# Moving layer 1's attention-gate modulation from layer 1's front into layer 0's front

**Profiler page.** One profiled execution on the slowest core, in us unless ns is written; L12 is line 12 of the kernel. 1 busy time (PEld: TensorE's weight loads), 2 busy tenths in 40 slices (PEclk: granted clock), 3 DMA queues, 4 the chain that ended last, 5 costly groups with the idle time before them and its releaser, 6 DMA issues.

```text
span 2677.8 us, 21617 instructions
## 1 busy us (share of the span) xinstructions
PE 1447.2 (54%) x6918; PEld 668.2 (25%) x6918; DVE 1525.3 (57%) x4024; ACT 360.1 (13%) x730; POOL 1484.9 (55%) x1546
## 2 busy tenths in 40 slices
PE   7997754545473755345433545459766537234433
PEld 3565310123221432012010112215433214001000
DVE  1446778666653464755566653433677646456742
ACT  1511210122201110110001101202112011000100
POOL 0005667665566465766676666530566665566664
PEclk9998876676786877667666776678867768666566
DMA  9848999997899899999999999898998999998997
GB/s 369 300 171 301 400 408 378 367 340 284 303 374 386 303 363 364 364 357 381 345 373 343 392 409 353 302 353 317 364 365 308 367 404 374 349 372 333 370 394 294
DMA packets 286799, 936.90 MB, mean 350 GB/s; under 512 B 27728, under 2 KB 28512, under 8 KB 286432
## 3 DMA queue, kind: packets, MB, share of 16 engines
q0 software_dynamic: 221184, 805.40, 78.8%
q1 hardware_dynamic: 64704, 129.78, 13.2%
q10 hardware_dynamic: 800, 0.34, 0.0%
HBM read 934.36 MB, written 1.05 MB: 349 GB/s over the span
## 4 chain that ended last, share of the span: by engine, by line
another core or an unknown queue 34%; PE 22%; DVE 19%; issue 13%; DMA 5%; POOL 4%; ACT 3%; SPq 1%; POOLq 0%; DVEq 0%; ACTq 0%
DVE RING L945 8%; PE wk L1823 4%; PE acc L1537 4%; POOL RING L864 3%; PE wk L1783 3%; PE wk L1612 2%; PE wk L1798 2%; DMA RING<-in_p_v,IDV 2%; PE wk L1522 1%; DVE TI L933 1%; DVE H L945 1%; PE wk L1568 1%; DMA H<-in_p_u,IDX 1%; DVE WR L945 1%
## 5 line engine op out<-in xcount | busy, mean ns | idle before, releaser
L864 POOL DMA_INDIRECT RING<-in_p_u,IDX x576 | 558.2, 969 | 521.1 <-DVE IDX L1264 190.0
L945 DVE SCALAR_TENSOR_TENSOR RING<-RING,acc 128x1024 f32<-128x1024 f32 x576 | 677.7, 1217 | 107.1 <-DMA RING<-in_p_u,IDX 34.2
L1537 PE MATMUL acc<-RING,ST 128*32 128x512 f32 x2020 | 500.2, 833 | 358.5 <-issue 171.9
L864 POOL DMA_INDIRECT RING<-in_p_v,IDV x505 | 484.9, 960 | 306.1 <-issue 134.3
L1537 PEld LDWEIGHTS acc<-RING,ST 128*32 128x32 f32 x2020 | 98.6, 137 | 593.5 <-issue 523.7
L1855 PE MATMUL wk<-SELW,WE 128*128 128x512 f32 x96 | 82.7, 951 | 255.7 <-DVE WE L970 155.9
L864 POOL DMA_INDIRECT H<-in_p_u,IDX x82 | 79.2, 966 | 142.0 <-DVE IDX L1264 94.3
L1537 PE MATMUL acc<-X,ST 128*32 128x512 f32 x304 | 117.1, 821 | 71.3 <-issue 53.6
L1537 PE MATMUL acc<-WR,ST 128*32 128x512 f32 x428 | 136.1, 798 | 2.6 <-DMA BC<-in_p_v,IDV 2.2
L864 POOL DMA_INDIRECT WR<-in_p_v,IDV x107 | 103.6, 968 | 46.1 <-issue 28.4
L945 DVE SCALAR_TENSOR_TENSOR H<-H,acc 128x1024 f32<-128x1024 f32 x82 | 99.9, 1218 | 29.2 <-DMA H<-in_p_u,IDX 28.2
(11 more groups left out here) (269 smaller groups left out, 2618.5 us busy)
## 6 DMA issues: line engine op xcount, KB each, us to landing
RING<-in_ada_w SPq DMA_DIRECT2D x28, 1024.0 KB, 14.3
WR<-in_ada_w SPq DMA_DIRECT2D x19, 1024.0 KB
WR<-in_p_w_q SPq DMA_DIRECT2D x18, 1024.0 KB
RING<-in_p_w_q SPq DMA_DIRECT2D x10, 1024.0 KB, 6.6
RING<-in_p_u,IDX POOLq DMA_INDIRECT x576
WR<-in_e_w_in SPq DMA_DIRECT2D x8, 1024.0 KB
WR<-in_o_w_in SPq DMA_DIRECT2D x8, 1024.0 KB
RING<-in_p_v,IDV POOLq DMA_INDIRECT x505
```

The lines of the kernel that those rows point to most:

```text
L864: pool.indirect_dma_start(out=row_at(row), out_offset=None, in_=tables[kind], in_offset=bass.IndirectOffsetOnAxis(ap=rows, axis=0)).then_i ...
L945: nc.vector.scalar_tensor_tensor(out=row_at(row), in0=row_at(row), scalar=1.0, in1=acc[:, 1, :], op0=ALU.mult, op1=ALU.mult, accum_out=A[: ...
L1537: ins = nc.tensor.matmul(acc[32 * g:32 * g + 32, 0, hf * 512:hf * 512 + 512], ST[:, c % 2, s, :], row_at(rows[g][0])[:, hf * 512:hf * 512 ...
```

**Starting point.**

| | before |
|---|---|
| time, median of 3 runs | 2654.46 us (2646.69 to 2659.05) |
| the profiled execution's own time | 2679.64 us |
| its span | 2677.8 us |
| mean granted TensorE clock | 0.73 |
| TensorE matmul busy | 1447.2 us (54%) |
| VectorE busy | 1525.3 us (57%) |
| ScalarE busy | 360.1 us (13%) |
| GpSimd busy | 1484.9 us (55%) |
| DMA | 936.90 MB, mean 350 GB/s |

**Task.**

```python
silu_c = jax.nn.silu(c)
for i in range(DEPTH):                       # DEPTH = 2
    mod = silu_c @ ada_w[i] + ada_b[i]       # (1024) @ (1024, 6144)
    sh1, sc1, g1, sh2, sc2, g2 = jnp.split(mod[:, None, :], 6, axis=-1)
    h_lat = modulate(rmsnorm(x, norm1_g[i]), sh1, sc1)
    ...                                      # even_mixer / odd_mixer: attention, then @ w_out
    x = x + g1 * y_lat
    h2 = modulate(rmsnorm(x, norm2_g[i]), sh2, sc2)
    ...
    out = peer(tokens, p_w_q[i], p_keys1[i], p_keys2[i], p_u[i], p_v[i])   # 128 gathered rows of u and of v per token
    x = x + g2 * out[:B * S].reshape(B, S, D)
return rmsnorm(x, final_g)
```

**Change tried.** Layer 1's `ada` pair 4, 5 is taken out of layer 1's front, split into two single items, and put into layer 0's front: the first ahead of the context attention, the second after its unit 0, with their turns and bias additions around units 0 to 3 and layer 0's own pair 8, 9 one unit later. The gate's spreading moves to step 120 of layer 0's gather stage. In layer 1's front the pair 6, 7 takes the place of the pair 4, 5, and the output projection waits for one half's turn before each half of its weights, instead of for both at its start.

```diff
@@ -169,9 +169,10 @@
     s += [("in", 0, 0, ctx), ("adaT", 0, 4, 2), ("adaD", 0, 4, 2), ("ada", 0, 6, 2)]
     s += [("poolA", CTX, 0), ("poolA", CTX, 1), ("tqk", 0, 2, "k"), ("tqk", 0, 3, "k"), ("poolA", CTX, 2), ("poolA", CTX, 3)]
     s += [("in", 0, 1, (2,)), ("rope", 0, 2, "q", 0), ("rope", 0, 2, "q", 1), ("in", 0, 1, (3,)), ("adaT", 0, 6, 2), ("adaD", 0, 6, 2)]
-    s += [("poolB", CTX, 0), ("poolB", CTX, 1), ("poolB", CTX, 2), ("poolB", CTX, 3), ("tqk", 0, 2, "q")]
-    s += att_close(0, CTX, 0, 6 * len(first), {0: [("rope", 0, 3, "q", 0)], 1: [("rope", 0, 3, "q", 1), ("ada", 0, 8, 2)], 2: [("tqk", 0, 3, "q")],
-                                               3: [("adaT", 0, 8, 2)], 4: [("adaD", 0, 8, 2)], 5: [("bc", 0, CTX, G1), ("ada", 1, 0, 2)],
+    s += [("poolB", CTX, 0), ("poolB", CTX, 1), ("poolB", CTX, 2), ("poolB", CTX, 3), ("tqk", 0, 2, "q"), ("ada", 1, 4, 1)]
+    s += att_close(0, CTX, 0, 6 * len(first), {0: [("rope", 0, 3, "q", 0), ("ada", 1, 5, 1), ("adaT", 1, 4, 1)],
+                                               1: [("rope", 0, 3, "q", 1), ("adaD", 1, 4, 1)],
+                                               2: [("tqk", 0, 3, "q"), ("adaT", 1, 5, 1), ("ada", 0, 8, 2)], 3: [("adaD", 1, 5, 1), ("adaT", 0, 8, 2)], 4: [("adaD", 0, 8, 2)], 5: [("bc", 0, CTX, G1), ("ada", 1, 0, 2)],
                                                7: [("adaT", 1, 0, 2)], 8: [("adaD", 1, 0, 2)]})
     s += [("out", 0, first, 0), ("outD", 0, first, 0), ("out", 0, first, 1), ("ada", 0, 10, 2), ("outD", 0, first, 1), *[("normA", 0, 2, t) for t in first],
           *[("normB", 0, 2, t) for t in first], ("adaT", 0, 10, 2), ("ada", 1, 2, 1), ("adaD", 0, 10, 2),
@@ -265,6 +266,7 @@
     put(f, 111, ("rope", 1, 0, "qk", 2))
     put(f, 113, ("tqk", 1, 0, "q"), ("tqk", 1, 0, "k"))
     att_wide(f, 1, PART, 114, 0, 8)
+    put(f, 120, ("bc", 1, LAT, G1))
     put(f, 127, ("mask", 1))
     return f
 
@@ -274,9 +276,8 @@
     first = (0,) if ALONE[1] else lat
     s = [("normA", 1, 1, 1), ("mask", 0), ("normB", 1, 1, 1), ("hT", 1, 1, second),
          ("in", 1, 2, second), ("rope", 1, 1, "k", 1), ("rope", 1, 1, "k", 2), ("tqk", 1, 1, "k")]
-    s += [("restA", 0), ("restM", 0), ("restE", 0), ("restA", 1), ("restM", 1), ("inV",), ("restB", 0), ("restE", 1), ("ada", 1, 4, 2),
-          ("restS", 0), ("restB", 1), ("restS", 1), ("restC", 0), ("restY", 0), ("restC", 1), ("adaT", 1, 4, 2), ("restT", 0), ("adaD", 1, 4, 2),
-          ("ada", 1, 6, 2), ("restY", 1), ("restT", 1), ("bc", 1, LAT, G1)]
+    s += [("restA", 0), ("restM", 0), ("restE", 0), ("restA", 1), ("restM", 1), ("inV",), ("restB", 0), ("restE", 1), ("ada", 1, 6, 2),
+          ("restS", 0), ("restB", 1), ("restS", 1), ("restC", 0), ("restY", 0), ("restC", 1), ("restT", 0), ("restY", 1), ("restT", 1)]
     s += [("out", 1, first, 0), ("adaT", 1, 6, 2), ("outD", 1, first, 0), ("out", 1, first, 1), ("adaD", 1, 6, 2), ("outD", 1, first, 1),
           ("normA", 1, 2, 0), ("ada", 1, 8, 2), ("normB", 1, 2, 0), ("hT", 1, 2, first), ("adaT", 1, 8, 2), ("adaD", 1, 8, 2)]
     return s + first_choice(1, first, [("ada", 1, 10, 2), ("adaT", 1, 10, 2)])
@@ -735,8 +736,6 @@
 
         def attended(l, st, tiles):
 
-            if (l, tiles) == (1, (0,)):
-                return "restT", 1
             return "attC", l, st, max(i for i, (tt, _) in enumerate(units(l)) if 2 * st + tt in tiles)
 
         def score_of(l, tile, h):
@@ -1772,11 +1771,14 @@
                 elif kind == "out":
                     _, l, tiles, b = s
                     st = tiles[0] // 2
-                    pe.wait_ge(*evac(attended(l, st, tiles)))
+                    if (l, tiles) != (1, (0,)):
+                        pe.wait_ge(*evac(attended(l, st, tiles)))
                     if l == 0:
                         pe.wait_ge(*evac(("poolB", st, 3)))
                     begin(s)
                     for jh in range(2):
+                        if (l, tiles) == (1, (0,)):
+                            pe.wait_ge(*evac(("restT", jh)))
                         w = weights(s + (jh,))
                         for a, tile in enumerate(tiles):
                             for jj in range(4):
```

**Predicted.** Layer 1's front was taken as bound by TensorE, without a gap, with DMA saturated close behind at 386 GB/s. From 2654.5 us, 6 saved and 2 lost gave 2650.5 us; it predicted 2650 us, range 2639 to 2664 us.

**Effect.** About level: a run takes 0.46% more time than it did.

| | before | after |
|---|---|---|
| median | 2659.4 us (2644.35 to 2672.22, 21 runs) | 2671.94 us (2661.5 to 2683.22, 21 runs) |
| the profiled execution's own time | 2679.64 us | 2667.99 us |
| its span | 2677.8 us | 2666.2 us |
| mean granted TensorE clock | 0.73 | 0.739 |
| TensorE matmul busy | 1447.2 us | 1451.6 us |

The ratio is 1.0046, interval 1.0029 to 1.0063: 12.5 us slower by the medians, against a forecast of 4 us less. The profiled executions stand the other way round, the one of before being 20 us above its kernel's median. So a second profile of before was taken, and what follows compares stages, not the two spans. Medians and ratios leave out slow runs, those over 1.5% above the fastest of the same kernel: one of the twelve with the shift of slots alone, and three of the twelve in the changed kernel's second series.

A forecast was written before the change was run, and what follows sets the result against it.

The forecast's parts named there:

- 6 us saved: Layer 1's front: 6.6 us of TensorE work leaves ahead of the output projection, a little more attention chain shows; 6 us saved.
- 2 us lost: Layer 0's front: 3.6 us of matmuls, about 1 us of turns and two ScalarE copies added, partly in idle time; 2 us lost.
- weights shouldn't become the new limit: Layer 1's front: DMA loses four blocks, 4 MB or 10.9 us at 386 GB/s, so weight loading should not bound it.
- The sum: Whole kernel: 2654.5 - 6 + 2 = 2650.5 us, 0.15% less, counted as no change by the half-per-cent bound.
- strongest way to a slower result: Four blocks stall layer 0's output projection 10.9 us, layer 1 gives nothing back: 2665 us; slower by over 0.5%: chance 0.10.
- a wait of 1.07 us that the attention's second half now shows: Layer 1's front: the second eight heads' softmax and value chain shows a little more, partly hidden by the split wait.
- expected to stay at clock 0.50: Layer 1's first score matmuls after the output projection: granted clock 0.50 expected to stay.
- over half of the added TensorE work would fall into idle time: Layer 0's front: first piece falls in a 1.74 us wait; TensorE was busy 2.11 of 4 us from 95 to 99 us.

The follow-up runs named there:

- the changed kernel's second series: The changed kernel, unchanged, run again on the same chip as the kernel with turned slots: 2669.89 us against 2658.63 us for before, ratio 1.0029.

**Why the prediction was wrong.**

The kernel became 12.5 us slower by the medians, ratio 1.0046 with an interval of 1.0029 to 1.0063. The prediction had 6 us saved, 2 us lost and 2650 us, and its range ended at 2664 us.

**The main cause is a wait that the change made without touching it.** The four weight blocks of the gate's columns, put into layer 0's front, push all later blocks up to the first expert choice on by four in a turn of nine slots, and the choices' blocks, which take the slots left longest ago, move with them. The weights of the context tokens' last expert choice in layer 0 then lie in a row of the gather ring until they are used at 263.8 us, and GpSimd, which issues its gathers in order, stops for 15.3 us where before it met its last such wait, of 4.7 us, on another row: 10.6 us more. With the shift of slots alone put into the kernel before, nothing else changed, the stop was there (15.9 us) and the kernel took 7.7 us more by the medians (ratio 1.0037, interval 1.0008 to 1.0066). With the turn of nine begun at the sixth slot, so that all blocks of layer 0 behind the four lay where they lay before, the stop was gone and the changed kernel came back to ratio 1.0003 (0.9979 to 1.0028), 9.9 us less by the medians than the changed kernel on the same chip. A third kernel, in which the turn skips the four blocks, lay between (ratio 1.0026, 0.9996 to 1.0056), though its stop was gone too; it decides nothing by itself.

**That "weights shouldn't become the new limit" was the step that failed.** The sum had no term at all for the places that the four blocks take. The step asked whether 4 MB fitted into DMA's time and whether TensorE would get its weights. It did: from 80 to 200 us the list of waits has none of TensorE for a DMA, and layer 0's output projection starts at 136.79 us with a wait of 0.39 us, as long as before. What it didn't ask is who else waits for the places that the blocks leave. The prediction did see the nine slots, but as a danger for TensorE, in its strongest way to a slower result: 10.9 us of stall at layer 0's output projection and no gain in layer 1, 2665 us. Neither happened.

**Six us saved in layer 1's front was right up to the first gather, and too much behind it.** The step took the pair's 3.6 us of matmuls, its turn and the spreading, 6.6 us, out of a stretch in which TensorE had no gap. From the pair's place to the output projection the profile shows 10.2 us instead of 15.3 us, 5.1 us less. The rest went mostly into a wait of 1.07 us that the attention's second half now shows, as the prediction said it would. A further 1.3 us came from the first score matmuls, which were expected to stay at clock 0.50 and had 0.81: the first sixteen take 5.4 us instead of 6.6 us. From the pair's place to the first gather it is 51.3 us instead of 57.2 us, by the means of five profiles with the short front and three with the long one: 5.9 us gained. That this meets the 6 us counted is in part luck, since the score matmuls' 1.3 us were not in the sum. At the fifth dot product 4.4 us are left of it (72.8 us instead of 77.2 us from the pair's place). The second gather now waits 2.2 us for TensorE: in layer 1 too the slots moved, and the weights of heads 2, 3 lie in rows that u gathers need, in ring row 5 among them, which the second gather fills. The gather's row names L1521, the transposes that follow those heads' score matmuls. In the timeline of the changed kernel this reads:

```profile
1865.51 0.94 POOL L863 DMA_INDIRECT H<-in_p_u,IDX  x1 [85.11 <-DVE IDX L1263]
1868.67 0.94 POOL L863 DMA_INDIRECT RING<-in_p_u,IDX  x1 [2.22 <-PE wk L1521]
```

In the kernel before, the second gather followed without a wait:

```profile
1877.32 0.94 POOL L864 DMA_INDIRECT H<-in_p_u,IDX  x1 [94.32 <-DVE IDX L1264]
1878.57 0.94 POOL L864 DMA_INDIRECT RING<-in_p_u,IDX  x1 [0.30 <-issue]
```

**Two us lost in layer 0's front was too little.** The step assumed that over half of the added TensorE work would fall into idle time. Only the first piece of 1.92 us did. The second, sixteen matmuls like the first, took 3.60 us, nearly twice as long. TensorE had waited 2.08 us shortly before, was busy 1.86 of 4 us from 93 to 97 us, and had a granted clock of 0.57 from 97 to 101 us, near the lower of its two levels (1.2 and 2.4 GHz). The two turns took 1.05 and 0.95 us, twice the 1 us counted for them. With all of this in, the output projection started 5.2 us later than in a changed kernel that leaves the four blocks and their matmuls out (63.1 us against 57.9 us, counted from one and the same matmul at about 74 us). Up to the first dot product of layer 0's fifth chunk of sixteen expert rows it was 7 to 9 us, where 2 us were counted.

**The sum as measured.** Shift of slots +9 to +12, pair in layer 0's front +5 to +9, layer 1's front -4 to -6, which makes +8 to +17 us against 12.5 us measured. These are delays inside the profiles; how much of each reaches the end isn't shown by them.

GpSimd's stop agrees with what the Trainium skill says in "Trainium Architecture — The Big Picture", section "Inside one NeuronCore": each engine has an instruction stream of its own, and engines meet only at semaphores. The third of four v gathers waited at such a point for 15.31 us, and the u gathers behind it in GpSimd's stream did not pass it: they were issued from 266.56 us on, after the fourth v gather, where in the kernel before they were issued from 249.53 us on, without a wait.

Left open: how much of a late start layer 0's long gather stage absorbs. From the fifth chunk of sixteen rows to the last one, the three profiles with an early fifth chunk took 1323 to 1328 us and the five with a late one 1314 to 1323 us, so some of it may be made up later; but single executions of one kernel differ by over 20 us in all. How far the pair's cost in layer 0's front reaches the end wasn't settled by times either: with the four blocks and their matmuls left out the ratio was 0.9985, with them in and layer 0's later blocks back in their old places 1.0003, and their intervals overlap (0.9957 to 1.0012 and 0.9979 to 1.0028).

**What to carry to other kernels.**

Where buffers are dealt in turn and shared between two producers, adding a block moves all that follow: compare the slot of every later block before and after, and ask for each who fills that place next and when the block in it is last used. A wait of an engine that issues in order also holds back what stands behind it: with the shift of slots alone some 11 us more of such a wait made layer 0's fifth chunk of expert rows 12 us later and the kernel 0.37% slower (interval 0.08% to 0.66%). Idle time read off one engine is a place for new work only piece by piece: here the first piece fitted into a wait of 1.74 us, and the other three didn't.

**What the runs showed of the hardware that was not expected.**

The granted clock from 20 to 40 us was 0.74 in three of the eight profiles, 0.83 in one and 1.00 in four, though all have the same instructions there (0.74 and 0.83 in the two of before, 1.00 and 0.74 in the two of after). With it one and the same matmul of layer 0's front came up to 3.5 us earlier or later (73.66 to 77.14 us). Two profiles of the unchanged kernel before differed by 17.7 us, 13 us of it by layer 1's first dot product (1887.50 against 1874.47 us), so a change of half a per cent is read from stages aligned at a common point and not from spans.
